# Transposes and value products of the dense stages: their blocks and the map buffers

### What is the reference?

```python
# A, differential attention: per block of 128 queries i and head h, two maps m
s = einsum('bqhmd,bkhmd->bhmqk', q_blk, k) * scale + bias          # keys 0 .. 128*(i+1)-1 count
p = softmax(where(dist >= 0, s, -inf))
w = p[:, :, 0] - lam * p[:, :, 1]
o = einsum('bhqk,bkhe->bqhe', w, v)
# D, attention over the 256 keys that an indexer selects, one map per block and head
_, sel = top_k(index_score, k_sel)
s = einsum('bqhd,bqkd->bqhk', q_blk, k[sel]) * scale + bias
o = einsum('bqhk,bqkd->bqhd', softmax(where(dist >= 0, s, -inf)), v[sel])
```

### Which lines change?

In A and D (g from 128 on) PE's block g runs the scores of unit g + 2, the transposes of unit g, and the values of unit g - 1. ACT copies the transposes of g in block g, and takes the values of four units one block later. The maps rotate over six buffers: the four of `SR`, `spare`, and row 2 of `ring_`. The latter is also the buffer of the third load of gate weights, which therefore moves from block 182 to behind the barrier that ends the stage.

```diff
@@ _bank_uses
-        if g == A0 - 1:
-            order += list(extras(g)) + turns(A0)
+        if g >= A0 - 1:
+            order += (turns(g) if g >= A0 else []) + list(extras(g))
@@
+        def map_buffer(a):
+
+            return SR[:, a % 4, :] if a < A0 else (SR[:, 0, :], SR[:, 1, :], SR[:, 2, :], SR[:, 3, :], spare[:, :],
+                                                   ring_[:, 2, :])[(a - A0) % 6]
@@ SP
-                if g in (178, 180, 182):
+                if g in (178, 180):
                     gate_weights((g - 178) // 2)
...
             stand(sp, 1)
+            gate_weights(2)
             gate_weights(3)
@@ PE
                 if g + 2 < len(UNITS) and not A0 - 2 <= g < A0:
                     score(g + 2)
-                weigh_values(g)
-                if g + 1 < len(UNITS) and g != A0 - 1:
+                if g >= A0:
+                    transpose_probs(g)
+                    if g > A0:
+                        weigh_values(g - 1)
+                else:
+                    weigh_values(g)
+                if g + 1 < A0:
                     transpose_probs(g + 1)
...
-                    transpose_probs(A0)
+            weigh_values(len(UNITS) - 1)
@@ ACT
-                if g + 1 < len(UNITS) and g != A0 - 1:
+                if g + 1 < A0:
                     copy_probs(g + 1)
-                if g % 4 == 3:
+                elif g >= A0:
+                    copy_probs(g)
+                if g % 4 == 3 and g < A0:
                     take_values(g // 4)
+                if g % 4 == 0 and g > A0:
+                    take_values(g // 4 - 1)
...
-                    copy_probs(A0)
...
+            take_values(len(UNITS) // 4 - 1)
-            for n in range(3):
+            for n in range(2):
                 act.wait_ge(g_in[n], 16)
@@ DVE, bias
-                    if a >= 4:
-                        dve.wait_ge(turn_full, USE[turns(unit_of_map(a - 4))[-1]][0] + 1)
+                    if 4 <= a < A0 or a >= A0 + 6:
+                        dve.wait_ge(turn_full, USE[turns(unit_of_map(a - (6 if a >= A0 else 4)))[-1]][0] + 1)
```

More of the change, by code:

```diff
@@ L1046, in transpose_probs @@
                     for q in range(c, min(c + 4, k1)):
-                        last = turn(o[:, (q - c) * P:(q - c + 1) * P], SR[:, a % 4, (q - k0) * P:(q - k0 + 1) * P], ident[:])
+                        last = turn(o[:, (q - c) * P:(q - c + 1) * P], map_buffer(a)[:, (q - k0) * P:(q - k0 + 1) * P], ident[:])
                     last.then_inc(turn_full, 1)
@@ L1328, in exps @@
                     act.wait_ge(scores_taken, a + 1)
-                    fn(SR[:, a % 4, 0:n], SR[:, a % 4, 0:n], ACT.Exp, scale=-1.0, bias=negm[:, col:col + 1],
+                    fn(map_buffer(a)[:, 0:n], map_buffer(a)[:, 0:n], ACT.Exp, scale=-1.0, bias=negm[:, col:col + 1],
                        accum_out=den[:, col:col + 1]).then_inc(probs_ready, 1)
@@ L1805, in bias @@
                         add = bias_strip(g // 8, wd)
-                    v.tensor_tensor_reduce(out=SR[:, a % 4, 0:wd], in0=score_place(a)[:, 0:wd], in1=add, scale=1.0,
+                    v.tensor_tensor_reduce(out=map_buffer(a)[:, 0:wd], in0=score_place(a)[:, 0:wd], in1=add, scale=1.0,
                                            scalar=neg_sink[:, h:h + 1] if name == "B" else HIGHEST,
@@ L1816, in difference @@
                 step(v.tensor_tensor(rec[:, c + 1:c + 2], rec[:, c + 1:c + 2], lam[:, 3:4], ALU.mult))
[L1817 to L1820, removed]
+                p0, p1 = map_buffer(a)[:, 0:wq], map_buffer(a + 1)[:, 0:wq]
+                step(v.tensor_scalar(p1, p1, rec[:, c + 1:c + 2], None, ALU.mult))
+                v.scalar_tensor_tensor(p0, p0, rec[:, c:c + 1], p1, ALU.mult, ALU.add).then_inc(diff_ready, 1)
             def turned_in(key):
```

### What does the profiler show before the change?

The page is one execution under the profiler, slowest core; times in us unless marked ns, Lnnn a source line. Parts: engine busy times, 40 slices in busy tenths (PEclk is TensorE's granted clock), DMA queues, the critical chain, the costliest instruction groups (busy, mean ns, idle before and its releaser), DMA issues.

```text
span 2083.9 us, 23190 instructions
## 1 busy us (share of the span) xinstructions
PE 1743.9 (84%) x7771; PEld 1252.3 (60%) x7772; DVE 1066.0 (51%) x1980; ACT 634.3 (30%) x1468; POOL 310.3 (15%) x296
## 2 busy tenths in 40 slices
PE   1887699999999777787999999999983789999940
PEld 1566578787778555566888888885432444444420
DVE  4449997989899666636223232322545111111137
ACT  0233233434434354455112121110120322223222
POOL 0000232333324100253000000000000100001025
PEclk9998799999999866899999999999996899999975
DMA  9163557768797421211212121201121496666334
GB/s 307 61 174 73 136 171 197 193 180 221 174 193 210 135 47 53 67 55 50 76 51 71 51 59 51 71 26 65 66 88 61 149 328 224 236 201 221 131 121 161
DMA packets 260167, 271.10 MB, mean 130 GB/s; under 512 B 63080, under 2 KB 214432, under 8 KB 260032
## 3 DMA queue, kind: packets, MB, share of 16 engines
q1 hardware_dynamic: 239792, 215.30, 36.3%
q0 software_dynamic: 9184, 33.36, 5.2%
q10 hardware_dynamic: 11096, 21.20, 2.8%
HBM read 261.03 MB, written 63.57 MB: 156 GB/s over the span
## 4 chain that ended last, share of the span: by engine, by line
PE 61%; DVE 19%; DMA 7%; issue 6%; ACT 4%; SPq 1%; POOL 1%; ACTq 0%; POOLq 0%; DVEq 0%
PE pb L1221 8%; PE psS L1117 6%; PE psS L1119 6%; PE psS L1118 6%; PE psS L1172 5%; DMA oT<-in_w_exp_up 4%; PE psS L1238 4%; DVE isel L1765 3%; DVE top L1764 3%; PE pb L916 3%; PE pb L917 2%; PE pb L918 2%; PE psT L1064 2%; PE psT L1047 2%; DVE SR L1806 2%
## 5 line engine op out<-in xcount | busy, mean ns | idle before, releaser
L1221 PE MATMUL pb<-oT,attn 128*128 x496 | 222.9, 603 | 15.8 <-DMA oT<-in_w_exp_up 15.7
L1329 ACT ACTIVATE SR<-SR,negm 128x128 f32<-128x128 f32 (+4 forms) x224 | 133.0, 594 | 265.2 <-DVE negm L1806 261.2
L1117 PE MATMUL psS<-uhi_r,ring_r 128*128 128x512 f32 x512 | 200.2, 391 | 3.6 <-DVE ring_r L1921 3.6
L1119 PE MATMUL psS<-uhi_r,ring_r 128*128 128x512 f32 x512 | 199.9, 390 | 0.0
L1118 PE MATMUL psS<-uT_r,ring_r 128*128 128x512 f32 x512 | 199.9, 390 | 0.0
L916 PE MATMUL pb<-uhi_r,ring_r 128*128 128x512 f32 x384 | 165.6, 431 | 11.9 <-DVE ring_r L1707 11.9
L1764 DVE MAX8 top<-isel 128x8 f32<-128x384 f32 (+5 forms) x192 | 170.9, 890 | 2.5
L1221 PEld LDWEIGHTS pb<-oT,attn 128*128 128x128 f32 x496 | 93.3, 193 | 124.8 <-issue 124.8
L1765 DVE MATCH_REPLACE8 isel<-top,isel 128x384 f32<-128x384 f32 (+5 forms) x192 | 168.2, 876 | 0.0
L918 PE MATMUL pb<-uhi_r,ring_r 128*128 128x512 f32 x384 | 154.8, 403 | 0.0
L917 PE MATMUL pb<-uT_r,ring_r 128*128 128x512 f32 x384 | 154.8, 403 | 0.0
(11 more groups left out here) (298 smaller groups left out, 3355.5 us busy)
## 6 DMA issues: line engine op xcount, KB each, us to landing
ring<-in_w_in SPq DMA_DIRECT2D x63, 512.0 KB, 3.8
oT<-in_w_exp_gate SPq DMA_DIRECT2D x31, 1024.0 KB
oT<-in_w_exp_up SPq DMA_DIRECT2D x31, 1024.0 KB
isel<-in_w_exp_down SPq DMA_DIRECT2D x31, 1024.0 KB
block_results<-attn ACTq DMA_DIRECT2D x31, 512.0 KB, 3.0
attn_r<-qk_leading SPq DMA_DIRECT2D x52, 256.0 KB, 5.2
attn_r<-qk_remaining SPq DMA_DIRECT2D x51, 256.0 KB, 5.7
qk_leading<-oT_r SPq DMA_DIRECT2D x48, 256.0 KB, 2.9
```

Source lines behind the costliest of these rows:

```text
L1117: mm(o, whi, hi, start=(k == 0), stop=False)
L1119: last = mm(o, wlo, hi, start=False, stop=(k == KT - 1))
L1221: last = mm(pb[r][:], XT[:, r, k * P:(k + 1) * P], expert_w[:, slot, k * HALF:(k + 1) * HALF], start=(k == 0), stop=(k == KT - 1))
L1329: fn(SR[:, a % 4, 0:n], SR[:, a % 4, 0:n], ACT.Exp, scale=-1.0, bias=negm[:, col:col + 1], accum_out=den[:, col:col + 1]).then_inc(probs_r ...
```

### What were the times without the change?

| | |
|---|---|
| median of 3 runs | 2088.12 us (2087.42 to 2091.29) |
| the profiled execution's own time | 2085.78 us |
| its span | 2083.9 us |
| PE busy | 1743.9 us (84%) |
| DVE busy | 1066.0 us (51%) |
| ACT busy | 634.3 us (30%) |
| POOL busy | 310.3 us (15%) |
| chain that ended last | PE 61%, DVE 19%, DMA 7%, issue 6%, ACT 4% |
| L1819, the last step of the difference, x32 | starts from 719.2 us to 876.9 us |
| L1047, the transposes | last start 981.4 us |

### Faster or slower?

The kernel now needs 0.83% less time.

| | before | after |
|---|---|---|
| median | 2089.70 us (4 runs, 2087.42 to 2094.35) | 2073.36 us (4 runs, 2069.56 to 2075.58) |
| profiled execution: its time, its span | 2085.78 us, 2083.9 us | 2069.56 us, 2067.6 us |
| PE, DVE busy | 1743.9 us, 1066.0 us | 1733.8 us, 1062.9 us |
| first to last start of A's difference | 719.2 to 876.9 us: 157.7 us | 715.4 to 857.4 us: 142.0 us |
| last difference to the first matmul of the gates | 876.9 to 989.1 us: 112.2 us | 857.4 to 969.1 us: 111.7 us |

The ratio is 0.9917 with a 95% interval of [0.9893, 0.9941]: 16.3 us faster by the medians, less than half of the 36 us that were forecast. Almost all of it lies in stage A (15.7 us).

The account below looks back on a forecast made before the run. Stage A was taken as bound by a loop through PE and DVE, afterwards by DVE, the busier engine. 2088 - 35 (A) - 5 (D) + 4 (late load, last value product) = 2052 us, between 2033 and 2072.

Parts of the forecast that it names:

- DVE and PE run one after the other in stage A: Stage A: bias, difference, transposes and next scores run in sequence; of 140 us DVE waits 46.6, PE 32.7.
- What is left is the busier engine: 105 us for 140, 35 us saved: Stage A: with older differences DVE's work, 89 us, binds; 105 us allowed for the 140, 35 us saved.
- strongest way to the other side: Stage A: the loop closes through ACT's copies, queued behind exponentials, at the same length; 2094 us, chance of slower 0.03.
- PE's clock rises as it idles less: Stage A: PE's 104 us of work shrinks below 89 us as its granted clock rises from 0.67.
- D gives 5 us: Stage D: the values' waits for copied transposes, 9.7 us with the other bank's, partly vanish, saving 5 us.
- The late gate load and the last value product cost 4 us: Gates: the third gate load lands later, and a last value product is added; together charged 4 us.

Follow-up runs that it names:

- combination earlier, four buffers: The changed kernel with the combination one block earlier and the maps of A and D rotating over the four buffers of before: 2073.21 us, ratio 0.9904.

### Why was the prediction right in direction and wrong in size?

**Main cause.** The change gained 16.3 us, because it made PE's transposes of mixer A independent of DVE's newest difference (the step that joins A's two maps): PE's waits for it fell from 32.7 us to 3.1 us, and stage A, counted from the first to the last start of the difference, took 142.0 us in place of 157.7 us. It gained no more because a second chain between the same two engines, which the old order had hidden, came to bind: a PSUM bank. In A's last three heads PE also transposes factors for mixer C into one of the two banks, 12 times, and DVE empties the bank by multiplying them with C's output (the combination). PE waited 25.0 us for that in 12 waits, and in none before. With the combination taken out of its bank one block earlier in DVE's order, and no other edit to the changed kernel, stage A went from 142.0 to 127.8 us and the kernel from 2073.4 to 2062.4 us.

**"DVE and PE run one after the other in stage A" (held).** Before, DVE idled 46.6 of 140 us for scores and PE 32.7 us for the difference. With the combination and the loads of group statistics both moved earlier, stage A took 114.9 us in place of 157.7 us, DVE busy 90%.

**"What is left is the busier engine: 105 us for 140, 35 us saved" (this step failed).** It took the busy time of the two engines with an allowance, and did not walk the new order through everything that they share. Measured were 15.7 us saved in all of stage A in place of 35. Two things were missed:
- The bank. The prediction did look at banks, and named as its strongest way to the other side that a bank would be freed too late, but by ACT's copies. The banks that hurt were those that DVE frees, and only for the 12 combinations. The diff shows the changed order of use in `_bank_uses`; the `g - 3` with which DVE places the combination stands in the kernel, unchanged.
- The statistics, small tables that DVE reads in A's first head. SP loads them in four pieces. Before, it issued these from 727.0 us on, each landed within 2.8 us, the last at 731.2 us, and DVE came to its first use at 736.6 us. After, SP issued them from 721.0 us and DVE was there at 727.8 us, when three had landed; the fourth, issued at 722.7 us, took 12.4 us, and DVE stood until 735.1 us. So it was less DVE's earlier arrival than one slow load: at 2.8 us it would have landed at 725.5 us. With the loads issued four blocks earlier the wait of 7.3 us was gone and stage A took 134.4 us instead of 142.0 us.

With both mended the kernel took 2050.14 us; the forecast for the change alone was 2052 us, in a range of 2033 to 2072 us, which 2073.36 us just missed. That the two totals meet is in part luck: stage A gave 42.8 us, more than the 35 forecast for it, and in the profiled execution the work behind the gates, which no edit touches, took 672.1 us against 661.5 us before. What stands is that DVE can be kept 90% busy there; that the change alone would bring it so far does not.

**"PE's clock rises as it idles less" (the rise held, its reason is not shown).** Over stage A the granted clock was 0.69 before, 0.77 after, and 0.90 with the combination and the loads both moved. PE's share of idle time was 28%, 30% and 22%: with the change the clock rose though PE idled no smaller share. By head the clock was 0.55, 0.71, 0.70, 0.80 before, 0.62, 0.80, 0.75, 0.87 after, and 0.79, 1.00, 0.83, 0.94 with both moved. The levels are 1.2 and 2.4 GHz, so 0.62 is mostly the lower one. The first head after holds PE's 7.3 us gap behind the statistics; with only the loads issued earlier the gap was gone and that head stood at 0.72. The Trainium skill, "Perfetto Trace Analysis", section "Matmul Optimizations", says that the matmul engine scales its power with its use, so that matmuls should be issued back to back. The first head agrees with it, 0.62 with the gap and 0.72 without; the idle shares over the stage do not order the clocks by themselves.

**"D gives 5 us" (missed, small).** In stage D PE's waits for ACT's copies ahead of the value products fell from 15.5 to 3.0 us, yet from A's last difference to the first matmul of the gates, the stage behind D, it took 112.2 us before and 111.7 us after. PE was busy 90.9 of 114 us before and 95.7 of 114 after, with 615 matmuls in place of 597, as the new order leaves work over from A. No run separated these.

**"The late gate load and the last value product cost 4 us" (too dear).** The third load of gate weights now stands behind the barrier ahead of the gates. PE's first weight load of the gates stood idle for 3.8 us and its first matmul for 3.6 us, before and after alike, and the gates took 433.3 us and 434.5 us. With the combination and the statistics also moved they took 433.2 us with the same late load, so no cost of it shows.

### What carries over to other kernels?

When the order of one engine changes, list every buffer and bank that its moved instructions share with others, and for each ask in which block of the other engine's order it is freed: a release that used to stand just behind the thing waited for anyway costs nothing until that thing moves forward. Here one block in DVE's order, a change of one digit in two lines, took the kernel from 2073.4 to 2062.4 us. The Trainium skill's "Perfetto Trace Analysis", section "Optimizing Tensor Performance", advises rotating matmul groups through PSUM banks so that eviction overlaps the next group; the two banks here did rotate, and still PE waited 25.0 us until the eviction was moved one block up in the order of the engine that does it.
A stage made faster also moves the transfers of its queues against each other: check when small loads land, and which other transfers are issued beside them, not only the engines.

### What did the runs show of the hardware?

Four loads of group statistics, 16 KB each, took 14.1 us after the change, from the first issue (721.0 us) to the last landing (735.1 us), and 4.2 us before it (727.0 to 731.2 us). The times from issue to landing of the four, before and then after (shortest, median, longest):

```profile
DMA to landing us min/median/max: 2.4/2.5/2.8
DMA to landing us min/median/max: 2.3/3.6/12.4
```

What stands beside the slow one is a pair of stores of 4 KB from ACT's queue. In 715 to 740 us after:

```profile
DMA  9999973566648799999999990100000000002000
GB/s 245 331 390 410 410 272 115 144 128 148 151 34 24 22 27 40 3 2 1 0 1 0 1 27 0 0 0 0 0 0 0 0 0 0 0 0 13 0 0 0
DMA packets 8083, 1.84 MB, mean 73 GB/s; under 512 B 7365, under 2 KB 7365, under 8 KB 8080
...
q10 hardware_dynamic: 2080, 0.01, 35.8%
...
nb<-group_stats SPq DMA_DIRECT2D x4, 16.0 KB, 3.6
gate_rows<-modT ACTq DMA_DIRECT2D x2, 4.0 KB, 12.9
```

Of 8083 packets 7365 are under 512 bytes. The two stores, 2080 packets of a few bytes each, took 35.8% of the sixteen engines' time in these 25 us and 12.9 us to land (median of the two). From 725 to 729 us the DMA engines show a busy share of 90% or more (the digit 9) while they move 0 to 3 GB/s. Between 731 and 735 us next to nothing moves, and still the fourth load landed only at 735.1 us; what fills these 4 us is not seen.

All six traces have the same loads and stores, at different distances (us of the span):

| kernel | last load issued | first store issued | slowest of the four loads |
|---|---|---|---|
| before | 728.7 | 732.8 | 2.8 us |
| the change | 722.7 | 722.8 | 12.4 us |
| combination earlier | 729.6 | 729.7 | 12.7 us |
| loads earlier | 723.2 | 726.5 | 4.6 us |
| both | 722.5 | 725.1 | 4.5 us |
| combination earlier, four buffers | 731.8 | 733.9 | 3.1 us |

A load took over 12 us in the two traces in which the store followed 0.1 us behind it, and in none in which it followed by 2 us or more. That points at the stores. No run moved the stores alone, so it is not shown that they held the load up.
